# A retention head's values and gate as seven half-block products in blocks 2 and 3

## The edit

In blocks 2 and 3 values and gate of a head are computed together as seven products of half blocks (`vg_product`: 2 halves of the depth x 2 token tiles x 2 x 3 = 24 matmuls each), which are added up on VectorE. The token sums that they need are made once per block (`x_sums`). Weights come in 1 MB halves through four half slots. The weight sums for values and gate (stored in `vg_w`) and those of the output projection are made in block 1 in six pieces per head: GpSimd does the four subtractions and the high part, VectorE the low part (of piece 4 GpSimd does both). The order of SyncE's queue in block 1 changes with it.

```diff
+XS_ORDER = (S1, S2, S3, S4)
+PIECES = 6
+FAST = 2
+VG_HALVES = 24
...
+        slot = [whl[i // 2][:, :, (i % 2) * HALF:(i % 2 + 1) * HALF] for i in range(4)]
...
 # SyncE, a head of block 1
+            def combining_head(b, h):
...
+                def load_piece(h, j):
+                    if j >= 2:
+                        sp.wait_ge(comb_lo.sem, at(comb_lo, j - 1))
+                    elif h > 0:
+                        sp.wait_ge(comb_lo.sem, Place("head", b, h - 1)(comb_lo, PIECES - 1 + j))
+                    for i in range(2):
...
+                        sp.dma_start(raw[j % 2][:, i * HALF:(i + 1) * HALF].rearrange("p (a n) -> p a n", a=2), src).then_inc(comb_raw[j % 2].sem, 16)
+
+                def store_piece(j):
+                    sp.wait_ge(comb_lo.sem, at(comb_lo, j + 1))
+                    for i in range(2):
...
+                        sp.dma_start(dst.rearrange("(q p) n -> p q n", p=P),
+                                     stage[:, i, :].rearrange("p (q n) -> p q n", q=4)).then_inc(comb_stored.sem, 16)
+
+                if h == 0:
+                    load_piece(0, 0)
+                    load_piece(0, 1)
+                for c in range(3):
+                    load_split(at, c, split_rows(h, c), CHUNK)
+                store_piece(0)
+                load_piece(h, 2)
+                load_split(at, 3, split_rows(h, 3), CHUNK)
...
+                load_split(at, 5, split_rows(h, 5), CHUNK)
+                store_piece(3)
+                load_piece(h, 5)
+                sp.wait_ge(o_mm.sem, at(o_mm, 4))
+                load_comb(t4hl, T4)
+                load_comb(t3hl, T3)
+                for c, q, first in ((6, T1, 0), (7, T2, HALF)):
...
+                    if c == 6:
+                        store_piece(4)
+                        if h < HEADS - 1:
+                            load_piece(h + 1, 0)
+                sp.wait_ge(yt_mm.sem, at(yt_mm, 4))
+                sp.dma_start(b22hl.bitcast(F32), split_rows(h, 7)[:, :, HALF:]).then_inc(b22_loaded.sem, 16)
+                store_piece(5)
+                if h < HEADS - 1:
+                    load_piece(h + 1, 1)
...
 # SyncE, a head of blocks 2 and 3
+                source = [half(0, 1), half(0, 0), half(2, 0), half(2, 1), half(1, 1), half(1, 0), half(3, 0), half(3, 1),
+                          sums(T2, 0), sums(T2, 1), sums(T3, 0), sums(T3, 1), sums(T4, 0), sums(T4, 1), sums(T1, 0), sums(T1, 1),
+                          half(5, 0), half(5, 1), comb_rows(h, T1), half(6, 0), comb_rows(h, T2), comb_rows(h, T3), half(6, 1), half(7, 1)]
+                for j, src in enumerate(source):
...
+                        sp.wait_ge(half_used.sem, at(half_used, j - 3))
+                    sp.dma_start(slot[j % 4].bitcast(F32), src).then_inc(half_ready[j % 4].sem, 16)
...
+                if b < FAST:
+                    for i in range(1):
+                        sp.wait_ge(comb_stored.sem, Place("head", b, HEADS - 1)(comb_stored, 2 * PIECES))
+                post_loads(b)
...
 # GpSimd
+            def comb_piece(at, j, own_lo=False):
+                pool.wait_ge(comb_raw[j % 2].sem, at(comb_raw[j % 2], 2 * (j // 2) + 2))
+                b11, b21, b12, b22 = [raw[j % 2][:, i * 512:(i + 1) * 512] for i in range(4)]
+                for n, (dst, plus, minus) in enumerate(((b11, b12, b11), (b12, b22, b12), (b22, b22, b11), (b21, b21, b22))):
...
+                    pool.tensor_tensor(dst, plus, minus, ALU.subtract).then_inc(comb_sum.sem, 1)
...
+                pool.tensor_scalar(stage[:, 0, :].bitcast(F32R), raw[j % 2], 1.0, 1.0, ALU.mult, ALU.mult).then_inc(comb_hi.sem, 1)
+                if own_lo:
...
+                    if b < FAST:
+                        for j in range(4):
+                            comb_piece(at, j)
...
+                    o_root(at)
+                    if b < FAST:
+                        comb_piece(at, 4, True)
+                    y_sums_lo(at)
+                    if b < FAST:
+                        comb_piece(at, 5)
...
 # TensorE, a head of blocks 2 and 3
+                    def vg_product(a, pos, half, bank, tiles=(0, 1), tile_done=None):
+                        if tiles[0] == 0:
+                            half_wait(pos)
+                        w = half_view(pos, 2)
+                        for t in tiles:
+                            for k in range(2):
+                                mm = three(ps[:, bank + t, :], x_lhs(a, 2 * half + k, t), [v[:, k, :] for v in w],
+                                           half == 0 and k == 0, half == 1 and k == 1)
...
+                    cross(3, False)
+                    vg_product(S1, 15, 1, 0)
+                    x_part_wait(S4)
+                    pe.wait_ge(a_new.sem, at(a_new, 4))
+                    vg_product(S4, 16, 0, 2)
+                    half_wait(17)
+                    vg_product(S4, 17, 1, 2, (0,), p3_mm)
+                    transpose_y(2)
+                    transpose_y(3)
+                    vg_product(S4, 17, 1, 2, (1,))
...
+                    part_wait(A22)
...
+                    out_product(A22, [t4hl[:, i, :] for i in range(2)], 0, t4_mm)
+                    transpose_y(0)
+                    transpose_y(1)
...
 # VectorE, the end of a head of block 1
-                        dve.wait_ge(sx_used.sem, at(sx_used, 1))
+                        dve.wait_ge(p_mm.sem, at(p_mm, 5))
                         add_product(4, 0, 1, 2)
+                        comb_less_hi(5)
```

More of the change, by code:

```diff
@@ L191, in build @@
         asum = {k: v.rearrange("p (t n) -> p t n", t=2) for k, v in asum.items()}
+        b22hl = fx[:, 0:2048].rearrange("p (l n) -> p l n", l=2)
+        vtmp = ff[:, 5120:6144].rearrange("p (t e) -> p t e", t=2)
+        late_mask = ff[:, 4096:4096 + BT]
+        quarter = lambda v: v.rearrange("p (k t) -> p k t", k=4)
+        xsum = {S1: quarter(ff[:, 4096:5120]), S2: quarter(ff[:, 5120:6144]),
+                S3: quarter(ff[:, 2048:3072]), S4: quarter(ff[:, 3072:4096])}
+        xtmp = quarter(ff[:, 0:1024])
+        xpart = {S2: [quarter(sx[:, 0, i * 1024:(i + 1) * 1024]) for i in range(2)],
+                 S3: [quarter(sx[:, 1, i * 1024:(i + 1) * 1024]) for i in range(2)],
+                 S1: [quarter(fx[:, 6144 + i * 1024:7168 + i * 1024]) for i in range(2)],
+                 S4: [quarter(fx[:, 8192 + i * 1024:9216 + i * 1024]) for i in range(2)]}
         usum = [sg[:, 2 * i:2 * i + 2, :] for i in range(2)]
@@ L278, in build @@
         h_add = count("h_added", head=16, credit=9)
[L279 to L283, removed]
+        comb_raw = [count(f"comb_raw_loaded{i}", head=PIECES, unit=16, since=1) for i in range(2)]
+        comb_sum = count("comb_sums", head=4 * PIECES, since=1)
+        comb_hi = count("comb_hi", head=PIECES, since=1)
+        comb_lo = count("comb_lo", head=PIECES, since=1)
+        comb_stored = count("comb_stored", head=2 * PIECES, unit=16, since=1)
         t_loaded = [count(f"comb_loaded{q}", head=1, unit=16, since=1) for q in range(4)]
         b22_loaded = count("b22_loaded", head=1, unit=16, since=1)
-        sx_used = count("sx_used", head=1, since=1, credit=1)
-        p_mm = count("product", head=4, since=1)
+        p_mm = count("product", head=5, since=1)
+        late_used = count("w_used_late", post=14, credit=2, since=FAST)
+        late_ready = [count(f"w_ready_late{i}", post=7, unit=16, since=FAST) for i in range(2)]
+        half_used = count("half_used", head=VG_HALVES, since=FAST)
+        half_ready = [count(f"half_ready{i}", head=VG_HALVES // 4, unit=16, since=FAST) for i in range(4)]
+        t4_ready = count("t4_loaded", head=1, unit=16, since=FAST)
+        t4_mm = count("t4_product", head=1, since=FAST)
+        p3_mm = count("last_gate_product_first_tile", head=1, since=FAST)
+        vg_copied = count("first_product_copied", head=1, since=FAST)
+        vg_sum = count("v_gate_sums", head=8, since=FAST)
+        x_sum = count("x_sums", post=10, since=FAST)
+        x_part_hi = count("x_sums_hi", post=4, since=FAST)
+        x_part_lo = count("x_sums_lo", post=4, since=FAST)
         p1_copied = count("product_copied", head=1, since=1)
@@ L402, in load_split @@
                 sp.dma_start(whl[c % 2][:, :, 0:width].bitcast(F32), src).then_inc(w_ready[c % 2].sem, 16)
[L404 to L454, removed]
@@ new lines, in fast_head, with half, sums @@
+            def fast_head(b, h):
+                at = Place("head", b, h)
+                def half(c, i):
+                    return split_rows(h, c)[:, :, i * HALF:(i + 1) * HALF]
+                def sums(q, i):
+                    return vg_w[(4 * h + q) * P:(4 * h + q + 1) * P, :, i * HALF:(i + 1) * HALF]
+                source = [half(0, 1), half(0, 0), half(2, 0), half(2, 1), half(1, 1), half(1, 0), half(3, 0), half(3, 1),
+                          sums(T2, 0), sums(T2, 1), sums(T3, 0), sums(T3, 1), sums(T4, 0), sums(T4, 1), sums(T1, 0), sums(T1, 1),
```

(141 more changed lines are left out.)

416 lines of the change are left out of this document (394 added, 22 removed).

## The program it belongs to

```python
def retention_layer(h, w_in, w_out):          # h: normed tokens
    proj = h @ w_in
    q, k, v, g = jnp.split(proj, [...], axis=-1)
    q, k = apply_rope(q), apply_rope(k) * 256 ** -0.5      # 4 heads of 256
    ...
    # per head and chunk: decayed scores within the chunk, a running state R across chunks
    o = o_inner + o_cross                                  # 4 heads of 512
    o = (o - mu) * lax.rsqrt(var + EPS)
    y = o * jax.nn.silu(g)
    return y @ w_out
```

## Where the time went without the edit

| | |
|---|---|
| time, median of 3 runs | 2462.72 us (2461.18 to 2463.23) |
| time of the profiled execution | 2461.14 us |
| its span | 2459.3 us |
| TensorE matmul busy | 2422.2 us, 98% |
| VectorE, ScalarE, GpSimd busy | 1336.3, 663.7, 216.5 us |
| DMA over the span | 525.17 MB, mean 214 GB/s |
| chain that ended last, TensorE's share | 93% |

### Profiler output for the unedited kernel

The page is one execution under the profiler, slowest core; times in us unless marked ns, Lnnn a source line. Parts: engine busy times, 40 slices in busy tenths (PEclk is TensorE's granted clock), DMA queues, the critical chain, the costliest instruction groups (busy, mean ns, idle before and its releaser), DMA issues.

```text
span 2459.3 us, 29097 instructions
## 1 busy us (share of the span) xinstructions
PE 2422.2 (98%) x11408; PEld 1998.9 (81%) x11408; DVE 1336.3 (54%) x1954; ACT 663.7 (27%) x1454; POOL 216.5 (9%) x202
## 2 busy tenths in 40 slices
PE   7999999999999999999999999999999999999998
PEld 6888888877888888888888888888888888888886
DVE  6554655577555565555645444554654445445384
ACT  2312312235121212223512122122452221313143
POOL 2111111221010000100000000000000000001000
PEclk9999999999999999999999999999999999999999
DMA  8667565655786648653565454644256546454433
GB/s 345 267 240 291 197 264 218 244 188 201 271 331 258 256 189 306 237 190 120 207 238 207 189 222 153 232 159 161 101 219 255 226 159 234 158 224 164 171 103 146
DMA packets 67192, 525.17 MB, mean 214 GB/s; under 512 B 6176, under 2 KB 6944, under 8 KB 38432
## 3 DMA queue, kind: packets, MB, share of 16 engines
q1 hardware_dynamic: 58224, 487.85, 52.5%
q10 hardware_dynamic: 8880, 36.18, 4.0%
HBM read 404.47 MB, written 119.54 MB: 213 GB/s over the span
## 4 chain that ended last, share of the span: by engine, by line
PE 93%; DVE 4%; issue 1%; DMA 0%; ACT 0%; POOL 0%; DVEq 0%; SPq 0%; POOLq 0%
PE ps L561 30%; PE ps L563 30%; PE ps L562 29%; PE ps L885 2%; PE ps L708 1%; DVE ff L1636 1%; PE ps L895 1%; DVE fr L1249 1%; PE ps L628 1%; DVE mx L1676 1%; DVE xlo L1249 0%; DMA raw<-in_stream 0%; DVE ff L1706 0%; PE ps L825 0%; DVE whl L1296 0%
## 5 line engine op out<-in xcount | busy, mean ns | idle before, releaser
L561 PE MATMUL ps<-whl,xhi 128*128 128x512 f32 (+1 forms) x1408 | 543.2, 386 | 2.6 <-DVE xlo L1249 2.6
L563 PE MATMUL ps<-whl,xlo 128*128 128x512 f32 (+1 forms) x1408 | 536.8, 381 | 0.0
L562 PE MATMUL ps<-whl,xhi 128*128 128x512 f32 (+1 forms) x1408 | 535.1, 380 | 0.0
L561 PE MATMUL ps<-xhi,whl 128*128 128x512 f32 x768 | 304.3, 396 | 18.1 <-DVE xlo L1253 16.3
L561 PEld LDWEIGHTS ps<-whl,xhi 128*128 128x128 f32 x1408 | 265.1, 188 | 52.8 <-DVE xlo L1249 1.9
L563 PEld LDWEIGHTS ps<-whl,xlo 128*128 128x128 f32 x1408 | 264.7, 188 | 51.4
L562 PEld LDWEIGHTS ps<-whl,xhi 128*128 128x128 f32 x1408 | 265.2, 188 | 48.0
L563 PE MATMUL ps<-xhi,whl 128*128 128x512 f32 x768 | 300.7, 392 | 0.0
L562 PE MATMUL ps<-xlo,whl 128*128 128x512 f32 x768 | 300.0, 391 | 0.0
L561 PE MATMUL ps<-whl,fr 128*128 128x512 f32 x576 | 230.8, 401 | 2.1 <-DVE whl L1291 2.1
L563 PE MATMUL ps<-whl,fr 128*128 128x512 f32 x576 | 228.0, 396 | 0.0
(11 more groups left out here) (153 smaller groups left out, 3246.3 us busy)
## 6 DMA issues: line engine op xcount, KB each, us to landing
whl<-split_w SPq DMA_DIRECT2D x108, 2048.0 KB, 7.8
split_w<-whl SPq DMA_DIRECT2D x44, 2048.0 KB, 7.2
raw<-in_stream SPq DMA_DIRECT2D x52, 1024.0 KB, 9.4
whl<-split_w SPq DMA_DIRECT2D x30, 1024.0 KB, 8.0
whl<-comb_w SPq DMA_DIRECT2D x24, 1024.0 KB, 5.4
comb_w<-ff SPq DMA_DIRECT2D x16, 1024.0 KB, 6.3
fr<-comb_w SPq DMA_DIRECT2D x12, 1024.0 KB, 5.0
sx<-comb_w SPq DMA_DIRECT2D x12, 1024.0 KB, 9.0
```

The costliest lines, as they stand in the source:

```text
L561: pe.matmul(dst, lhs[0], rhs[0], start=start, stop=False)
L562: pe.matmul(dst, lhs[0], rhs[1], start=False, stop=False)
L563: return pe.matmul(dst, lhs[1], rhs[0], start=False, stop=stop)
```

## On the chip

New time over old: 1.043, so slower.

The changed kernel takes 2569.45 us (median of 4 runs, 2564.16 to 2570.57) against 2462.82 us: ratio 1.043, 95% interval 1.0412 to 1.0448. It is slower by 106.6 us, where 30 us had been forecast.

A forecast was written before the change was run, and what follows sets the result against it. TensorE was taken to bound the kernel, any wait of it being time lost. From 2462.7 us, 44 won and 50, 13 and 12 lost gave about 2493 us; predicted 2492 us, range 2470 to 2510.

The forecast's parts named there:

- The direction and the mechanism: Whole kernel: slower (chance 0.87), as block 1's weight loads, queued behind late stores, make TensorE wait.
- 44 us for 192 matmuls fewer: Values and gate, blocks 2 and 3: 24 matmuls fewer in each of 8 heads, 0.23 us apart, win about 44 us.
- 12 us of new waits: Blocks 2 and 3: less work between a head's last state product and first transposes; 1 to 2 us per head, 12 in all.
- The passages from head to head in block 1: Next head's weights, queued behind piece 5's store, land near 16.5 us after the head's end; three passages cost about 50 us.
- the way through the queue: Block 1 passages: 2 MB of weights behind 1 MB of store and 1 MB of raw load, estimated at 13 us.
- The 7.7 us: Landing time of a 2 MB load, taken as by itself; the 13 us at block 1's passages were estimated from it.
- the one ahead of the post part: Head 3 to post part, block 1: store lands, then 2 MB load; near 18 us, some 5 covered, cost 13 us.
- these four places: Block 1: three passages from head to head, about 50 us, and head 3 to the post part, 13 us.

## Afterwards

### Why the prediction was wrong

The direction and the mechanism were right, the size was not: +30 us were forecast and +106.6 us measured, outside the range that ended at 2510 us. The main cause of the loss is the order of the instructions that SyncE issues in block 1: loads that TensorE waits for stand behind stores of the weight sums (made in six pieces per head) that are released late. With such loads moved ahead at two places of the queue, and the work and the bytes as they were, the kernel took 2483.13 us instead of 2569.45.

The gain in blocks 2 and 3 came out near its size. Forecast were 44 us for 192 matmuls fewer, less 12 us of new waits, so 32 us. By the traces blocks 2 and 3 take 1182.5 us instead of 1212.6, so 30.1 us; in all six kernels that were run beside it, with block 1 altered in different ways, these blocks took 1182 to 1183 us. That the 12 us nearly fit is in part luck. They were meant as waits in all eight heads; the trace has a wait for the state's low part in each head of block 3 (1.33, 1.33, 1.61, 1.33 us) and none in the heads of block 2. The rest, some 8 us, is pace: 128x512 matmuls without a wait start 0.2334 us apart on average instead of 0.2322 (some 5 us), and the transposes take some 3 us more. No part of the loss comes from the new products.

The passages from head to head in block 1 had the right cause and were priced too low. The forecast said that the next head's weights stand behind the store of the last weight piece, which waits for VectorE after the head's last matmul, that the store is issued 3.9 us after the head's end (its own terms, 1.2 and 2.3 us, give 3.5) and that the weights, with 13 us for the way through the queue, land 16.5 us after it. Measured at the second head's end: the store is issued 3.6 us after the end, and the weights land 19.8 us after it. The wrong term is the way through the queue, 16.2 us: 3.6 us in which SyncE issues the store and the raw load, which the estimate left out, and 12.6 us for the weight load to land. The 7.7 us from which the 13 were estimated are not a load by itself, as the forecast had it, but the median beside the other transfers of the kernel before (109.49 MB in 418 us, 262 GB/s). The estimate also took the store for 1 MB; it is a high and a low part of 1 MB each, so that 3 MB lie ahead of the weights instead of 2. The three waits are 59.5 us instead of 50, and the one ahead of the post part is 14.35 us against 13 forecast.

The step that failed is the sum: it has no other term for block 1 than these four places, 50 + 13 = 63 us, and 139.5 us were measured up to the first matmul of block 2. It took for granted, without a reason, that the other loads of a head, which had never been waited for, would stay hidden, and that TensorE keeps its pace. The four places measured 73.8 us. Four things were missing:

- The last output weights stand behind the store of the fifth piece, whose low part GpSimd makes in 4.9 us after 7.6 us of other work on it. TensorE waits 2.8 to 5.6 us ahead of one product in each head, 19.4 us in all. The same reading of the queue that found the passages would have found it.
- The first head waits 4.20 us for its first weights, behind 2 MB of raw pieces, 4.24 us for a later load behind a piece's store, and 4.40 us for VectorE: 12.8 us.
- Behind the waits TensorE is slow: after a passage the granted clock is at 0.51, with twelve matmuls in 5 us instead of twenty-four. Compared matmul by matmul with the kernel before, and with the waits taken off, the starts are some 27 us further apart in sum up to block 2.
- Other short waits for VectorE, some 7 us.

With the four places (73.8 us) this makes up the 139.5 us. The 27 us are what the recorded waits leave over; in the first 5 us behind each wait of 4 us or more the clock is 0.50 to 0.69.

That the order of the queue is the main cause was shown by moving instructions alone, with the same work and the same bytes. With the next head's first weights issued ahead of the last piece's store (after the last head, the post part's first two) the kernel took 2492.77 us, 76.7 us less than the changed kernel, and the four long waits were gone. With the last output weights moved too it took 2483.13 us, 86.3 us less. With the queue as it was but the piece's low part made earlier, by GpSimd, it took 2541.80 us, and each passage's wait fell from 20 to 10 or 11 us. That GpSimd's added work (429.9 us busy instead of 216.5) sets the pace is thereby ruled out: it did more there (455.3 us), and the kernel was faster.

What is not settled is the rest. The best order tried, with every weight load ahead of the pieces and VectorE doing the low parts of the values ahead of a piece, took 2480.56 us, ratio 1.008 to the kernel before (1.0064 to 1.0097); since 30.1 us are won in blocks 2 and 3, block 1 still costs 48.7 us. Of these, 2 us lie ahead of its first matmul and some 33 us are waits, 13.5 of them for weights and some 19 for VectorE; the other 14 us are again starts further apart. So more of the waits that are left are for VectorE than for weights. Moving every weight load ahead of the pieces without that step of VectorE had made the kernel slower, by 36.6 us against the two moves alone, since VectorE then stood up to 17 us at a piece that waited for a store: the pieces are a chain of their own through one buffer. With the two moves, the heads of block 1 and the start of the post part move 154.94 MB in 463 us, where the heads before moved 109.49 MB in 418 us, and a 2 MB load lands in 13.2 us there (12.6 in the changed kernel, 10.7 in the best order) instead of 7.8. Whether a second stage buffer, or fewer bytes, would take the rest away was not tried.

### What to carry to other kernels

Where one queue issues both the loads that the busiest engine waits for and the stores of side work, read the queue line by line: each instruction is as late as the latest release ahead of it. The price of side work on idle engines is then not its busy time, but how late the next prefetch is issued, plus the issue and the transfer of all that stands ahead of it. When one such place is found, look for the same pattern at every other load of the stage, and in the other engines' in-order streams, before adding up the sum.

### What the hardware showed that had not been expected

The issue itself costs time: two raw loads of 512 KB in rows of 2 KB held SyncE for 2.55 us (1.13 and 1.38 us each), and right behind a 1 MB load and 2 MB of stores one of them took 3.37 us, in the kernel with the best order (that the filled queue holds it is not shown); a 1 MB load of output weights in the kernel before took 0.52 to 0.61 us. A load that could have gone long before was not issued while SyncE waited for another instruction's release. The Trainium skill ("DMA: Bandwidth & Descriptors", Anatomy of one DMA — SWDGE (gpsimd) path) says that a semaphore wait happens on the issuing sequencer and that the DMA engines only consume their queues; it says so where it treats DMAs issued by GpSimd, and for SyncE, which issues these, the trace agrees: behind the waiting store the next head's weights were issued 7.1 us after the head's end, and once they stood in front of it 19 us ahead of the end (873.09 and 892.5 us).

The same 2 MB load landed in a median of 7.8 us in block 1 before and in 12.6 us after, with the mean rate of these heads at 262 and 284 GB/s: a mean rate that is hardly higher than before does not tell that a single load is as quick as before.
